# The last product turned round: rows of m held in the array, w_o streamed 512 columns wide, y stored by row

## The chip, the cores and the metric

One Trainium2 chip, all of its 8 cores, each running the same program on its own share of the data with no exchange between them. The time is that of the slowest core, in microseconds (us) on the device. Each core has TensorE (PE in the profile; PEld is its weight load), VectorE (DVE), ScalarE (ACT), GpSimd (POOL) and SyncE (SP), which here issues every DMA.

## The reference, cut to what matters

```python
def merge_out(x, y_c, y_s, g_c, g_s, w_conv_o, w_sb_o, w_o):
    m = (jax.nn.sigmoid(g_c) * jnp.einsum('btc,cd->btd', y_c, w_conv_o)
         + jax.nn.sigmoid(g_s) * jnp.einsum('bte,ed->btd', y_s, w_sb_o))
    return x + jnp.einsum('btd,de->bte', m, w_o)
```

Ahead of this stand an RMSNorm, one projection into ten sections of 1024 columns, a short convolution and an attention by stick-breaking over 8 heads. D_MODEL is 1024; a core has 128 prompt rows of its own and the 16 rows of one running stream. `merge_out` is the end of the layer, and its last line, `m W_o` plus the input, is what is changed. All is float32.

## The kernel before, in words

Activations lie turned: the 128 partitions hold 128 of the 1024 features, the free axis holds rows (tokens). A core's "own" rows are OW = 146 columns: 128 prompt rows, 2 that are not used at this point, and 16 rows of its stream. A product of own rows with a weight is done in 8 blocks of 128 output features; a block (`own_product`, line 451) is 8 matmuls over the contraction, with a 128x128 piece of the weight stationary and 146 columns streamed. In float32 each matmul shows as two instructions, so a block has 16. Blocks go by turns into two PSUM banks (`own_bank`); a block may begin when VectorE or ScalarE has emptied the bank of the block two before it (`own_out`).

Weights come through a ring of 8 slots of 128x1024 floats (512 KB each), one slot for one block, loaded by SP in the order of `plan.stream`. The load of item n waits until item n-8 has been used (`used`). The last sixteen items are the 8 blocks `("so", j)` of w_sb_o and the 8 blocks `("o", j)` of w_o, so the load of `("o", j)` is issued when the block `("so", j)` has been computed.

The end of the program, which the change touches:

- TensorE: 8 blocks `so`, then 8 blocks `o`. The first block `o` waits for `m_ok`.
- VectorE, for every block `so`: a product with the gate, which empties the bank (line 1139, `gate_s`), and an add that gives block j of m (line 1141, `q_then_m`, `m_ok`). For every block `o`: the add of the input x (line 1145, `y_conv`).
- ScalarE and GpSimd have no work there.
- SP: after the last load of w_o the stores of head 7 and three small outputs (lines 325 to 358), then for each block of y one store of 73 KB (line 361).

For keys and values the kernel already has products in float32r, a form that takes one pass instead of two: each operand is split in a high part (ScalarE, rounded) and a low part (the rest), and high*high, low*high and high*low are added up (lines 512 to 514). The tiles of those splits, `w_kv_hi`/`w_kv_lo` and `x_hi`/`x_lo`, are free at the end of the program. For the scores of samples, four heads are put side by side into four groups of 32 columns of the array (line 587).

Of the kernel before, what the change touches and what calls it, by code (L numbers as in the profile page):

```python
# [45 lines left out]
BANK = 512  # L46
EPS = 1e-6
# [56 lines left out]
class Plan:  # L104


    def __init__(self):
# [39 lines left out]
        self.add_own(*[("so", j) for j in range(KC)], *[("o", j) for j in range(KC)])  # L147
        self.stream += self.own[before:]
# [13 lines left out]
def build(nc, d):  # L162
    plan = Plan()
    with ExitStack() as ctx:
# [47 lines left out]
        x_sum = m1[:, :, :].rearrange("p k c -> p (k c)")[:, 0:WIDE]  # L212
        qsq, rq, rx = m1, gs, zs[:, :, :].rearrange("p h c -> p (h c)")[:, 0:WIDE]
# [27 lines left out]
        stored = sem("rest_stored")  # L241

# [49 lines left out]
        def raw(item):  # L292
            return w[:, slot(item), :]
# [20 lines left out]
        with nc.Block() as block:  # L314
            @block.sync
            def _(sp):
# [22 lines left out]
                for item in plan.stream[n:]:  # L339
                    if item[0] == "stores":  # L340

                        if item[1] >= 1:
                            store_head(item[1] - 1)
                        continue
                    load(n)
                    n += 1
                    if n == X_LOADS:

                        sp.wait_ge(own_full, 2)
                    if X_LOADS <= n < X_LOADS + KC:  # L350
                        sp.dma_start(x[:, n - X_LOADS, :], d["x"][n - X_LOADS]).then_inc(x_in[n - X_LOADS], 16)
# [12 lines left out]
                sp.wait_ge(stored, 16 * (3 + KC))  # L364
# [73 lines left out]
            def _(pe):  # L438
# [229 lines left out]
                for j in range(KC):  # L668
                    own_product(("o", j), lambda k: qn[:, k, :],
                                lambda k: pe.wait_ge(m_ok, k + 1) if j == 0 else None)  # L670

            @block.scalar
            def _(act):
# [200 lines left out]
                for h in range(HEADS):  # L874
# [20 lines left out]
                    if h in SAMPLE_HEADS:  # L895
                        copy_a_samples(SAMPLE_HEADS[h])

            @block.vector
            def _(dve):
# [214 lines left out]
                for h in range(HEADS):  # L1114
# [99 lines left out]
```

## Time and profile before

| | |
|---|---|
| median of 3 runs | 513.04 us (512.97 to 513.09) |
| profiled execution, first to last instruction, slowest core (7) | 483.2 us |
| the rest of the median, around that span | 29.8 us (513.04 - 483.2) |
| spans of the 8 cores | 466.2 to 483.2 us |
| TensorE busy | 464.1 us (96%) |
| VectorE, ScalarE, GpSimd busy | 295.8, 176.1, 106.0 us |

A time of its own is not given for the profiled execution beside its span, so the median stands for it, and changes of the span are added to the median. Busy shares are means over the whole program; what the change is worth is read from the last 35 us, in the timeline, where each row has the start, the length, the engine, the line, and in square brackets how long the engine stood idle before it and who ended that.

### The profile page before, as it was taken

To read this page: it belongs to the slowest core of one execution; us is meant where nothing else is said; L and a number is where in the kernel's file an instruction comes from. 1 tells how busy PE (TensorE), PEld (TensorE's weight loads), DVE (VectorE), ACT (ScalarE), POOL (GpSimd) and SP (SyncE) were. 2 spreads that over 40 slices of the span, in tenths; PEclk is the share of its full clock that TensorE was granted. 3 is DMA by queue.
4 is the path that set the end of the run, shared out by engine and by line. 5 is a ranking of instruction groups with operands and counts; after the bars stand their busy time and mean duration, and the time that the engine had idled before them with its cause. 6 is when DMAs were issued, how large, how long until landed. Compare 5 with 4: busy or idle time off the path is not lost.

```text
span 483.2 us, 7546 instructions; the slowest of 8 cores (466.2 to 483.2 us)
## 1 busy us (share of the span) xinstructions
PE 464.1 (96%) x3116; PEld 452.5 (94%) x3116; DVE 295.8 (61%) x387; ACT 176.1 (36%) x292; POOL 106.0 (22%) x84
## 2 busy tenths in 40 slices
PE   3998799979999999999999999999999999999997
PEld 3997699879999999999999999999999999999997
DVE  3457485997786468539639739739536854953221
ACT  2224335351443463354354354344236336231000
POOL 4027402881033022103203203203301220100000
PEclk9999988877888888889999999999999999999999
DMA  7999988645210700600430440461351151056681
GB/s 208 328 325 332 319 261 215 183 161 178 85 43 15 217 0 7 185 39 1 115 115 0 123 150 0 136 182 45 98 176 45 48 168 57 22 163 209 214 268 39
DMA packets 22258, 66.14 MB, mean 137 GB/s; under 512 B 3376, under 2 KB 6576, under 8 KB 22224
## 3 DMA queue, kind: packets, MB, share of 16 engines
q1 hardware_dynamic: 22224, 65.66, 43.9%
q8 instruction: 25, 0.41, 0.4%
q14 instruction: 9, 0.07, 0.1%
HBM read 63.72 MB, written 1.93 MB: 136 GB/s over the span
## 4 chain that ended last, share of the span: by engine, by line
PE 89%; DMA 5%; DVE 4%; issue 0%; SPq 0%; DVEq 0%
PE own_bank L451 34%; PE group L512 13%; PE group L514 13%; PE group L513 13%; DMA w_ring<-in_w_B 4%; PE own_bank L569 4%; PE group L533 3%; PE group L614 2%; DVE small L966 2%; DMA w_ring<-in_w_C 1%; DVE x L982 1%; PE group L554 1%; PE group L525 1%; PE group L524 1%; PE group L555 1%; PE group L556 1%
## 5 line engine op out<-in xcount | busy, mean ns | idle before, releaser
L451 PE MATMUL own_bank<-own_x_normed,w_ring 128*128 128x146 f32 (+1 forms) x992 | 142.3, 306 | 9.0 <-DVE small L970 2.6
L451 PEld LDWEIGHTS own_bank<-own_x_normed,w_ring 128*128 128x128 f32 x992 | 138.1, 206 | 11.5 <-issue 5.3
L512 PE MATMUL group<-x_hi,w_kv_hi 128*128 128x352 f32 x384 | 128.2, 334 | 0.0
L514 PE MATMUL group<-x_hi,w_kv_lo 128*128 128x352 f32 x384 | 127.1, 331 | 0.0
L513 PE MATMUL group<-x_lo,w_kv_hi 128*128 128x352 f32 x384 | 126.9, 331 | 0.0
L513 PEld LDWEIGHTS group<-x_lo,w_kv_hi 128*128 128x128 f32 x384 | 76.1, 198 | 0.0
L512 PEld LDWEIGHTS group<-x_hi,w_kv_hi 128*128 128x128 f32 x384 | 75.9, 198 | 0.0
L514 PEld LDWEIGHTS group<-x_hi,w_kv_lo 128*128 128x128 f32 x384 | 75.8, 197 | 0.0
L405 POOL TENSOR_TENSOR w_kv_lo<-w_ring,w_kv_hi 128x1024 fp32r<-128x1024 f32 x16 | 40.1, 2509 | 161.6 <-ACT w_kv_hi L724 161.6
L907 DVE RECIPROCAL k_rstd<-k_rstd 128x352 f32<-128x352 f32 x24 | 56.3, 2345 | 9.5 <-ACT k_rstd L676 9.5
L1025 DVE TENSOR_TENSOR k_lo<-k_squared,k_hi 128x352 fp32r<-128x352 f32 x24 | 12.5, 525 | 53.0 <-ACT k_hi L777 52.6
L428 POOL TENSOR_TENSOR k_lo<-k,k_hi 128x352 fp32r<-128x352 f32 x24 | 22.8, 948 | 93.6 <-ACT k_hi L802 93.6
L774 ACT ACTIVATE k_squared<-group,bias 128x352 f32<-128x352 f32 x24 | 13.3, 555 | 58.7 <-PE group L514 58.7
L793 ACT ACTIVATE v_turned<-group,bias 128x352 f32<-128x352 f32 x24 | 13.3, 555 | 56.6 <-PE group L514 56.6
L1065 DVE TENSOR_TENSOR_SCAN one_minus_beta<-one_minus_beta 128x1056 f32<-128x1056 f32 x8 | 18.9, 2358 | 19.6 <-ACT one_minus_beta L818 19.6
L1039 DVE SCALAR_TENSOR_TENSOR k<-k,qk_gain,k_rstd 128x352 f32<-128x352 f32 x24 | 28.7, 1195 | 0.8
L416 POOL TENSOR_TENSOR x_lo<-x,x_hi 128x1056 fp32r<-128x1056 f32 x8 | 20.1, 2535 | 28.6 <-ACT x_hi L737 28.6
L818 ACT ACTIVATE one_minus_beta<-group 128x1056 f32<-128x1056 f32 x8 | 8.4, 1052 | 37.0 <-PE group L557 37.0
L569 PE MATMUL own_bank<-a_turned,v 128*128 128x128 f32 x144 | 19.3, 284 | 0.0
L966 DVE SCALAR_TENSOR_TENSOR small<-conv_in,conv_taps,small 128x146 f32<-128x146 f32 x16 | 18.5, 1159 | 0.6
L569 PEld LDWEIGHTS own_bank<-a_turned,v 128*128 128x128 f32 x144 | 17.7, 195 | 1.1
L451 PE MATMUL own_bank<-y_conv,w_ring 128*128 128x146 f32 x128 | 17.7, 291 | 0.0
(138 smaller groups left out, 581.2 us busy)
## 6 DMA issues: line engine op xcount, KB each, us to landing
x<-in_x SPq DMA_DIRECT2D x8, 528.0 KB, 14.9
w_ring<-in_w_C SPq DMA_DIRECT2D x8, 512.0 KB, 8.6
w_ring<-in_w_h SPq DMA_DIRECT2D x8, 512.0 KB, 8.8
w_ring<-in_w_B SPq DMA_DIRECT2D x8, 512.0 KB, 8.7
w_ring<-in_w_z_c SPq DMA_DIRECT2D x8, 512.0 KB, 9.8
w_ring<-in_w_q SPq DMA_DIRECT2D x8, 512.0 KB, 15.3
w_ring<-in_w_k SPq DMA_DIRECT2D x8, 512.0 KB, 5.6
w_ring<-in_w_v SPq DMA_DIRECT2D x8, 512.0 KB, 7.6
```

The source lines that it names most:

```text
L405: pool.tensor_tensor(wl[:, m % 2, :, :], raw(item).rearrange("p (k e) -> p k e", k=KC), wh[:, m % 2, :, :].bitcast(F32), ALU.subtract).the ...
L416: pool.tensor_tensor(xl[:, k, :], x[:, k, :], xh[:, k, :].bitcast(F32), ALU.subtract).then_inc(x_lo, 1)
L428: pool.tensor_tensor(k_lo[:, cols], kn[:, h % 2, cols], k_hi[:, cols].bitcast(F32), ALU.subtract).then_inc(k_low, 1)
L451: mm = pe.matmul(o, raw(key)[:, k * P:(k + 1) * P], r, start=k == 0, stop=k == KC - 1)
L512: pe.matmul(o, wh[:, m % 2, k, :], xh[:, k, cols], start=k == 0, stop=False)
L513: pe.matmul(o, wh[:, m % 2, k, :], xl[:, k, cols], start=False, stop=False)
L514: mm = pe.matmul(o, wl[:, m % 2, k, :], xh[:, k, cols], start=False, stop=k == KC - 1)
L569: mm = pe.matmul(own_block(("pv", h))[:, 0:OWN], v[rows, h % 2, at_slot(t), :], at[rows, at_slot(t), :], start=t == 1, stop=t == 0)
L907: dve.reciprocal(r, r).then_inc(newton, 1)
L966: dve.scalar_tensor_tensor(out=tap[:, 0:OW], in0=src, scalar=wr, in1=tap[:, 0:OW], op0=ALU.mult, op1=ALU.add).then_inc(tap_ok, 1)
L1039: dve.scalar_tensor_tensor(out=kn[:, h % 2, cols], in0=kn[:, h % 2, cols], scalar=qk_g[:, 1:2], in1=rk[:, cols], op0=ALU.mult, op1=ALU.mul ...
L1065: dve.tensor_tensor_scan(young_first, young_first, young_first, 1.0, ALU.mult, ALU.bypass).then_inc(scanned, 1)
```

## The change

The product `o` is turned round. Rows of m become the stationary operand and w_o, loaded now as 8 pieces of 128 input features by 1024 output features, is streamed 512 columns at a time. For the 128 prompt rows there are two halves of 512 output columns in one PSUM group ("Y"); in each, for every k of 8, three float32r matmuls. The 16 stream rows (with 16 others beside them, 32 in all) go through four groups of 32 columns, each with 256 of the 1024 output columns, in plain float32, into the other PSUM group ("YS"); they stand between the matmuls of the first half. ScalarE makes the high parts of m and w_o (into `w_kv_hi` and `x_hi`), VectorE the low parts (into `w_kv_lo` and `x_lo`), inside its loop over the blocks `so`. The input x is loaded once more, by row (`x_rows` 512 KB, `x_small_rows` 128 KB), ahead of the first piece of w_o. The output is added in pieces of 512, 256 (stream rows), 256 and 256 columns and stored by row.

```diff
@@ SP
+                    if item == ("o", 0):
+
+                        block_full(sp, ("co", HEADS - 1))
+                        sp.dma_start(x_rows, d["x_rows"]).then_inc(rows_in, 16)
+                        sp.dma_start(x_small_rows, d["x_small_rows"]).then_inc(rows_in, 16)
                     load(n)
...
-                for j in range(KC):
-                    block_read(sp, ("o", j))
-                    sp.dma_start(d["y"][:, j, :], yc[:, j, :]).then_inc(stored, 16)
+                sp.wait_ge(y_ok, 1)
+                sp.dma_start(d["y"][:, 0:BANK], y_rows[:, 0:BANK]).then_inc(stored, 16)
+                sp.wait_ge(y_ok, 2)
+                sp.dma_start(d["y_small"], y_small_rows).then_inc(stored, 16)
+                for n in range(2):
+                    sp.wait_ge(y_ok, 3 + n)
+                    cols = slice(BANK + n * NARROW, BANK + (n + 1) * NARROW)
+                    sp.dma_start(d["y"][:, cols], y_rows[:, cols]).then_inc(stored, 16)
@@ TensorE
-                for j in range(KC):
-                    own_product(("o", j), lambda k: qn[:, k, :],
-                                lambda k: pe.wait_ge(m_ok, k + 1) if j == 0 else None)
+                group_free(pe, "Y")
+                group_free(pe, "YS")
+                for half in range(2):
+                    o, cols = group("Y")[:, half * BANK:(half + 1) * BANK], slice(half * BANK, (half + 1) * BANK)
+                    for k in range(KC):
+                        if half == 0:
+                            pe.wait_ge(m_ok, k + 1)
+                            loaded(pe, ("o", k))
+                            for j in range(GROUP):
+                                rows = slice(j * QROWS, (j + 1) * QROWS)
+                                mm = pe.matmul(group("YS")[rows, 0:NARROW], qn[:, k, OW - QROWS:OW],
+                                               raw(("o", k))[:, j * NARROW:(j + 1) * NARROW],
+                                               start=k == 0, stop=k == KC - 1, skip_group_check=True)
...
+                            pe.wait_ge(w_o_hi, k + 1)
+                            pe.wait_ge(m_low, k + 1)
+                        pe.matmul(o, mh[:, k, :], w_oh[:, k, cols], start=k == 0, stop=False)
+                        pe.matmul(o, ml[:, k, :], w_oh[:, k, cols], start=False, stop=False)
+                        if half == 0:
+                            pe.wait_ge(w_o_lo, k + 1)
+                        mm = pe.matmul(o, mh[:, k, :], w_ol[:, k, cols], start=False, stop=k == KC - 1)
+                    mm.then_inc(full, 1)
@@ ScalarE
+                def m_and_w_o_high(k):
+
+                    act.wait_ge(m_ok, k + 1)
+                    act.activation(mh[:, k, :], qn[:, k, 0:OWN], ACT.Copy).then_inc(m_high, 1)
+                    loaded(act, ("o", k))
+                    act.activation(w_oh[:, k, :], raw(("o", k)), ACT.Copy).then_inc(w_o_hi, 1)
+
+                for k in range(KC):
+                    m_and_w_o_high(k)
@@ VectorE
+                def m_lower(k):
+                    dve.wait_ge(m_high, k + 1)
+                    dve.tensor_tensor(ml[:, k, :], qn[:, k, 0:OWN], mh[:, k, :].bitcast(F32), ALU.subtract).then_inc(m_low, 1)
+
+                def w_o_lower(k):
+                    dve.wait_ge(w_o_hi, k + 1)
+                    dve.tensor_tensor(w_ol[:, k, :], raw(("o", k)), w_oh[:, k, :].bitcast(F32), ALU.subtract).then_inc(w_o_lo, 1)
+
                 for j in range(KC):
                     key = ("so", j)
                     block_full(dve, key)
@@
                     dve.tensor_tensor(qn[:, j, :], gs[:, j, :], m1[:, j, :], ALU.add).then_inc(m_ok, 1)
-                for j in range(KC):
-                    key = ("o", j)
-                    block_full(dve, key)
-                    dve.tensor_tensor(yc[:, j, :], own_block(key)[:, 0:OW], xr[:, j, HALO:XO], ALU.add).then_inc(block_out(key), 1)
+                    if j >= 1:
+                        m_lower(j - 1)
+                    if j >= 3:
+                        w_o_lower(j - 3)
+                m_lower(KC - 1)
+                for k in range(KC - 3, KC):
+                    w_o_lower(k)
+                dve.wait_ge(rows_in, 32)
+                group_full(dve, "Y", 1)
+                dve.tensor_tensor(y_rows[:, 0:BANK], group("Y")[:, 0:BANK], x_rows[:, 0:BANK], ALU.add).then_inc(y_ok, 1)
+                dve.tensor_tensor(y_small_rows, group("YS")[:, 0:NARROW], x_small_rows, ALU.add).then_inc(y_ok, 1)
+                group_full(dve, "Y", 2)
+                for n in range(2):
+                    cols = slice(BANK + n * NARROW, BANK + (n + 1) * NARROW)
+                    dve.tensor_tensor(y_rows[:, cols], group("Y")[:, cols], x_rows[:, cols], ALU.add).then_inc(y_ok, 1)
```

`mh`, `ml`, `w_oh`, `w_ol` are names for the tiles `w_kv_hi`, `w_kv_lo`, `x_hi`, `x_lo`. What stands on VectorE at the first blocks `so` before, each row with the semaphores it waits for:

```order
L1139 TENSOR_TENSOR gate_s<-own_bank0,gate_s 128x146 [waits own_block_out1,own_block_out0,own_block_full]
L1141 TENSOR_TENSOR q_then_m<-gate_s,m_of_conv 128x146 [waits own_block_out0]
L1139 TENSOR_TENSOR gate_s<-own_bank1,gate_s 128x146 [waits own_block_out0,own_block_out1,own_block_full]
L1141 TENSOR_TENSOR q_then_m<-gate_s,m_of_conv 128x146 [waits own_block_out1]
L1139 TENSOR_TENSOR gate_s<-own_bank0,gate_s 128x146 [waits own_block_out0,own_block_full]
```

And what stands there after, from the second block `so` to the fifth (L1198 and L1200 are the old L1139 and L1141):

```order
L1198 TENSOR_TENSOR gate_s<-own_bank1,gate_s 128x146 [waits own_block_out0,own_block_out1,own_block_full]
L1200 TENSOR_TENSOR q_then_m<-gate_s,m_of_conv 128x146 [waits own_block_out1]
L1187 TENSOR_TENSOR w_kv_lo<-q_then_m,w_kv_hi 128x128 [waits m_hi_ok]
L1198 TENSOR_TENSOR gate_s<-own_bank0,gate_s 128x146 [waits own_block_out0,own_block_full]
L1200 TENSOR_TENSOR q_then_m<-gate_s,m_of_conv 128x146 [waits own_block_out0]
L1187 TENSOR_TENSOR w_kv_lo<-q_then_m,w_kv_hi 128x128 [waits m_hi_ok]
L1198 TENSOR_TENSOR gate_s<-own_bank1,gate_s 128x146 [waits own_block_out0,own_block_full]
L1200 TENSOR_TENSOR q_then_m<-gate_s,m_of_conv 128x146 [waits own_block_out1]
L1187 TENSOR_TENSOR w_kv_lo<-q_then_m,w_kv_hi 128x128 [waits m_hi_ok]
L1191 TENSOR_TENSOR x_lo<-w_ring,x_hi 128x1024 [waits w_o_hi_ok]
L1198 TENSOR_TENSOR gate_s<-own_bank0,gate_s 128x146 [waits own_block_out1,own_block_out0,own_block_full]
```

Between the gate products, which empty the banks, there are now the low parts of m (from the second block) and of w_o (from the fourth), each behind a semaphore of ScalarE. On TensorE, the end of the blocks `so` and the first blocks `o` before:

```order
L451 MATMUL own_bank1<-silu_z_then_y_s,w_ring 128x146 [waits own_block_out1,w_in7]
L451 MATMUL own_bank1<-silu_z_then_y_s,w_ring 128x146 x7
L451 MATMUL own_bank0<-q_then_m,w_ring 128x146 [waits m_ok,own_block_out0,w_in0]
L451 MATMUL own_bank0<-q_then_m,w_ring 128x146 [waits m_ok] x7
L451 MATMUL own_bank1<-q_then_m,w_ring 128x146 [waits own_block_out1,w_in1]
L451 MATMUL own_bank1<-q_then_m,w_ring 128x146 x7
```

And after, the same place with the first two k of the first half (L472 is the old L451):

```order
L472 MATMUL own_bank1<-silu_z_then_y_s,w_ring 128x146 [waits own_block_out1,w_in7]
L472 MATMUL own_bank1<-silu_z_then_y_s,w_ring 128x146 x7
L699 MATMUL group1<-w_ring,q_then_m 32x256 [waits m_ok,w_in0,group_out1,group_out0]
L699 MATMUL group1<-w_ring,q_then_m 32x256 x3
L706 MATMUL group0<-x_hi,w_kv_hi 128x512 [waits m_lo_ok,w_o_hi_ok]
L707 MATMUL group0<-x_hi,w_kv_lo 128x512
L710 MATMUL group0<-x_lo,w_kv_hi 128x512 [waits w_o_lo_ok]
L699 MATMUL group1<-w_ring,q_then_m 32x256 [waits w_in1,m_ok]
L699 MATMUL group1<-w_ring,q_then_m 32x256 x3
L706 MATMUL group0<-x_hi,w_kv_hi 128x512 [waits m_lo_ok,w_o_hi_ok]
```

Each k of the first half goes from the whole array to four column groups and back; the second half has the three wide matmuls alone.

## Rows read from the trace of the kernel before

**Rows 1.** Spans of the cores, with the mean granted clock of TensorE.

```profile
core 4: 466.2 us, clock 0.996
core 7: 483.2 us, clock 0.936
```

**Rows 2.** Page: chain of work that ended last, by engine.

```profile
PE 89%; DMA 5%; DVE 4%; issue 0%; SPq 0%; DVEq 0%
```

**Rows 3.** Timeline of core 7: start, us, engine, line, xcount [idle before].

```profile
450.73 2.32 SPq L321 DMA_DIRECT2D w_ring<-in_w_o  x2
...
456.73 0.31 DVE L1139 TENSOR_TENSOR gate_s<-own_bank,gate_s 128x146 f32<-128x146 f32 x1 [1.34 <-PE own_bank L451]
457.07 0.31 DVE L1141 TENSOR_TENSOR q_then_m<-gate_s,m_of_conv 128x146 f32<-128x146 f32 x1
458.72 0.31 DVE L1139 TENSOR_TENSOR gate_s<-own_bank,gate_s 128x146 f32<-128x146 f32 x1 [1.34 <-PE own_bank L451]
...
464.51 16.11 PE L451 MATMUL own_bank<-q_then_m,w_ring 128*128 128x146 f32 x128
464.71 0.31 DVE L1139 TENSOR_TENSOR gate_s<-own_bank,gate_s 128x146 f32<-128x146 f32 x1 [1.34 <-PE own_bank L451]
...
480.65 0.31 DVE L1145 TENSOR_TENSOR y_conv<-own_bank,own_x 128x146 f32<-128x146 f32 x1 [1.69 <-PE own_bank L451]
```

**Rows 4.** DMA issues begun in 450:452 and in 464:466: KB, us to landing.

```profile
w_ring<-in_w_o SPq DMA_DIRECT2D x1, 512.0 KB, 6.6
...
w_ring<-in_w_o SPq DMA_DIRECT2D x1, 512.0 KB, 5.1
```

**Rows 5.** Busy time by stretch, core 7; last columns: PEclk, DMA share, GB/s.

```profile
450.50:454.50 4.00, 4.00 (x34) 4.00 (x33) 1.24 (x4) 0.00 (x0) 0.00 (x0) 1.00 0.97 324
454.50:458.50 4.00, 4.00 (x34) 4.00 (x33) 1.24 (x4) 0.00 (x0) 0.00 (x0) 1.00 1.03 299
```

**Rows 6.** Single lines: duration in ns, min/median/max.

```profile
L724 ACT ACTIVATE w_kv_hi<-w_ring x16: 1044/1047/1052, 104.4 to 381.7; 128x1024 fp32r<-128x1024 f32 x16
...
L810 ACT ACTIVATE q_hi<-q_then_m x8: 298/310/312, 148.7 to 393.6; 128x128 fp32r<-128x128 f32 x8
...
L1046 DVE TENSOR_TENSOR q_lo<-q_then_m,q_hi x8: 282/282/284, 150.3 to 396.3; 128x128 fp32r<-128x128 f32 x8
...
L1068 DVE TENSOR_TENSOR beta<-beta,one_minus_beta x8: 1257/1257/1261, 160.5 to 433.1; 128x1055 f32<-128x1055 f32 x8
```

**Rows 7.** Timeline of TensorE: float32r matmuls, the first and last of seven.

```profile
396.39 0.33 PE L512 MATMUL group<-x_hi,w_kv_hi 128*128 128x352 f32 x1
...
397.36 0.33 PE L512 MATMUL group<-x_hi,w_kv_hi 128*128 128x352 f32 x1
```

**Rows 8.** Timelines of TensorE: column groups, the matmuls behind them, a plain run.

```profile
429.49 1.09 PE L587 MATMUL group<-w_ring,q_then_m 128*32 128x512 f32 x8
430.37 0.25 PE L589 MATMUL group<-k_samples,q_then_m 128*32 128x16 f32 x8
...
430.55 0.52 PE L451 MATMUL own_bank<-own_x_normed,w_ring 128*128 128x146 f32 x2
...
464.51 0.66 PE L451 MATMUL own_bank<-q_then_m,w_ring 128*128 128x146 f32 x4
```

**Rows 9.** Issues to landing, and two adds: count | busy, mean ns.

```profile
out_y<-y_conv SPq DMA_DIRECT2D x1, 73.0 KB, 1.7
...
out_k_small<-k_samples SPq DMA_DIRECT2D x1, 128.0 KB, 3.4
...
L1025 DVE TENSOR_TENSOR k_lo<-k_squared,k_hi 128x352 fp32r<-128x352 f32 x24 | 12.5, 525 | 53.0 <-ACT k_hi L777 52.6
...
L1145 DVE TENSOR_TENSOR y_conv<-own_bank,own_x 128x146 f32<-128x146 f32 x8 | 2.5, 310 | 13.1 <-PE own_bank L451 13.1
```

**Rows 10.** TensorE behind waits: timeline of core 4, stretches of core 7.

```profile
88.06 2.25 PE L451 MATMUL own_bank<-own_x_normed,w_ring 128*128 128x148 f32 x16 [2.55 <-DVE small L970]
...
103.95 4.26 PE L451 MATMUL own_bank<-own_x_normed,w_ring 128*128 128x148 f32 x21 [4.84 <-DVE small L970]
...
104.00:108.00 4.00, 1.96 (x9) 1.87 (x9) 3.86 (x5) 1.33 (x2) 3.32 (x2) 0.70 0.50 168
108.00:112.00 4.00, 4.00 (x23) 4.00 (x23) 2.35 (x7) 1.33 (x2) 0.39 (x1) 0.66 0.16 46
```

More of the change, by code:

```diff
@@ L46 @@
 BANK = 512
+NARROW = D // GROUP
 EPS = 1e-6
@@ L146, in __init__ @@
         before = len(self.own)
-        self.add_own(*[("so", j) for j in range(KC)], *[("o", j) for j in range(KC)])
-        self.stream += self.own[before:]
+        self.add_own(*[("so", j) for j in range(KC)])
+        self.use("YS", 1)
+        self.use("Y", 2)
+        self.stream += self.own[before:] + [("o", k) for k in range(KC)]
         self.loads = [s for s in self.stream if s[0] != "stores"]
@@ L212, in build @@
         x_sum = m1[:, :, :].rearrange("p k c -> p (k c)")[:, 0:WIDE]
+        w_oh, w_ol = xh[:, :, 0:D], xl[:, :, 0:D]
+        mh, ml = wh[:, 0, :, :], wl[:, 0, :, :]
+        x_rows = yc[:, :, :].rearrange("p k c -> p (k c)")[:, 0:D]
+        x_small_rows = xr[:, :, :].rearrange("p k c -> p (k c)")[:, 0:NARROW]
+        y_rows = u[:, :, :].rearrange("p k c -> p (k c)")[:, 0:D]
+        y_small_rows = xo[:, :, :].rearrange("p k c -> p (k c)")[:, 0:NARROW]
         qsq, rq, rx = m1, gs, zs[:, :, :].rearrange("p h c -> p (h c)")[:, 0:WIDE]
@@ L241, in build @@
         stored = sem("rest_stored")
+        rows_in, m_high, m_low = sem("x_rows_in"), sem("m_hi_ok"), sem("m_lo_ok")
+        w_o_hi, w_o_lo, y_ok = sem("w_o_hi_ok"), sem("w_o_lo_ok"), sem("y_rows_ok")
         def pieces_of(g):
@@ L1168 @@
         same["w_" + name] = blocks[n * KC:(n + 1) * KC]
-    for name, w in (("co", w_conv_o), ("so", w_sb_o), ("o", w_o)):
+    for name, w in (("co", w_conv_o), ("so", w_sb_o)):
         same["w_" + name] = by_block(w[0])
+    same["w_o"] = np.ascontiguousarray(w_o[0]).reshape(KC, P, D)
     prompt = x_prompt[0]
@@ L1186 @@
         cv = cache_v[0, c].reshape(CT, P, pairs, 2, HD).transpose(2, 1, 3, 0, 4).reshape(pairs, P, 2 * CT * HD)
-        maps.append({**same, "x": np.ascontiguousarray(wide.T).reshape(KC, P, WIDE), "x_own": by_part(narrow),
+        x_small_rows = np.zeros((GROUP, QROWS, NARROW), np.float32)
+        x_small_rows[:, QROWS - DS:] = x_sample[c].reshape(DS, GROUP, NARROW).transpose(1, 0, 2)
+        maps.append({**same, "x_rows": np.ascontiguousarray(own), "x_small_rows": x_small_rows.reshape(P, NARROW), "x": np.ascontiguousarray(wide.T).reshape(KC, P, WIDE), "x_own": by_part(narrow),
                      "visible": visible, "state": by_part(state_conv[0, c]),
@@ L1201 @@
     rows = lambda a: a.transpose(2, 1, 0).reshape(a.shape[2], D)
-    y_prompt = np.concatenate([rows(o["y"])[:OWN] for o in out])[None]
-    y_sample = np.stack([rows(o["y"])[SAMP:] for o in out])
+    y_prompt = np.concatenate([o["y"] for o in out])[None]
+    y_sample = np.stack([o["y_small"].reshape(GROUP, QROWS, NARROW)[:, QROWS - DS:].transpose(1, 0, 2).reshape(DS, D) for o in out])
     k_meta, v_meta = out[-1]["k_small"].transpose(2, 1, 0)[DS:], out[-1]["v_small"][DS:]
```

6 lines of the change are left out of this document (4 added, 2 removed).

## The prediction, made before the changed kernel was run

> **What bounds the kernel now.** I read the spans of the cores first: core 7 is the slowest with 483.2 us, and it sets the time [rows 1]. The chain that ended last is TensorE for 89% [rows 2]. Then the timeline of its last 35 us [rows 3]. Eight blocks `so` end one every 1.995 us (VectorE's first row behind each starts at 456.73, 458.72, ..., 464.71). The eight blocks `o` follow without a gap, 464.71 to 480.65, 15.94 us. TensorE never waits in either product, and VectorE stands idle 1.34 us of each 2.0. After the last block 483.2 - 480.65 = 2.55 us remain: one add of 0.31, a store that lands in 1.7 [rows 9], and 0.54 for issue and the closing wait. So whatever lengthens TensorE's sequence here, or puts a wait into it, is paid in full.
>
> **The change, term by term** (times on core 7's clock).
>
> *First term: a wait inside the blocks `so`.* ScalarE and VectorE run in program order. ScalarE does m high 0, w_o high 0, m high 1, w_o high 1 and so on; VectorE must do m low 1 before it may empty the bank of block `so` 3. So the bank of block 3 depends on m high 1, this on w_o high 0, and this on the landing of the first piece of w_o. That load is issued at 450.73 as before [rows 3] and took 6.6 us [rows 4]: it would land at 457.3. But 640 KB (0.655 MB) of input rows are now queued right ahead of it, and the DMA engines are full there: share 0.97 and 1.03, 324 and 299 GB/s [rows 5]. 0.655 MB at some 310 GB/s is 2.1 us, so it lands at 459.4. Then:
> - w_o high 0: 1.05, to 460.5; m high 1: 0.31, to 460.85; m low 1: 0.28, to 461.2 [rows 6], with some 0.04 for each hand-over; gate product of block 3: 0.31, to 461.55 [rows 3].
> - TensorE wants that bank for block 5 when block 4 is done, at 458.72 [rows 3]. It waits 2.8 to 2.9 us.
>
> VectorE is then behind. Block 5 ends at 463.55. Meanwhile VectorE adds block 3 of m (0.31) and waits for m high 2, which stands behind w_o high 1. The second piece lands 0.524 MB / 0.3 = 1.75 us after the first, at 461.15; high to 462.2, m high to 462.55, m low to 462.85. Low part of w_o, 128x1024: by the 128x1055 row of 1257 ns [rows 6], scaled, 1.23 us, to 464.1; gate product of block 4 to 464.45. TensorE waits 0.9 for its bank. From here one round of VectorE is 0.31 + 0.31 + 0.28 + 1.23 and hand-overs, 2.25 us against TensorE's 2.0, so block 7 waits another 0.25. Sum: 2.9 + 0.9 + 0.25 = about 4.1 us. Bounds: if the extra rows cost the load nothing, the first wait is 0.8 and the sum 2.0; if the loads slow one another as at the worst (2.8 us later), 4.9. I take 4.1 because the engines show no free share.
>
> Is the rest late too? The last piece of w_o is issued when block 7 ends (468.7) and lands some 5.1 to 5.5 later [rows 4], its high part is ready at 475.1, its low part at 476.4. TensorE comes to k = 7 at 468.7 + 7 x 1.41 = 478.6 by the next term. Hidden, with about 2 us of cover; with the fast price below the cover is nearly nothing, but no gain either.
>
> *Second term: the product itself.* Removed: 128 instructions, 15.94 us. Added wide matmuls, 48 of 512 columns in float32r. No row has this width. Seven starts of 352 columns are 0.97 us apart over six steps, 0.161 us each [rows 7], at a granted clock of full 2.4 GHz, where 352 columns in one pass are 0.147. So 512 columns are 0.213 + 0.003 to 0.014; scaled in full it would be 0.235. I take 0.22: 48 x 0.22 = 10.6 us (bounds 10.4 and 11.3).
> Added small groups, 8 of 4 matmuls of 256 columns in float32, two passes each. The four column groups run side by side: eight instructions of 512 columns start at 429.49 and the next form follows at 430.37 [rows 8], 0.88 us, of which each pass is 0.44. So 256 columns are 0.44 for both passes. The way back to the whole array costs more: from 429.49 to 430.55 is 1.06, 0.18 more than the passes, of which the 16-column forms need a few hundredths; and the second matmul behind it starts at 0.52 - 0.29 = 0.23 us after the first, where a plain run has (0.66 - 0.29)/3 = 0.124 [rows 8]. With some hundredths on the way in, 0.31 a visit. 8 x (0.44 + 0.31) = 6.0 us. Bounds: 0.45 and 0.85 a visit, 3.6 and 6.8.
> The Trainium skill, "TensorEngine Tiling (Array Packing)", section "Key Properties", says that a change of the tiling mode, and not only of the tile, drains TensorE. This speaks against the change, which switches 16 times; the rows agree in kind, and by a free switch the sum would be the rival B below.
> Together 10.6 + 6.0 = 16.6 against 15.94: +0.6 (bounds -1.9 and +2.2). The product is no gain: one pass instead of two, but three products and the switches.
>
> *Third term: the end.* Behind the last matmul now stand two adds of 256 columns in turn. From 146 columns at 310 ns and 352 at 525 [rows 9], 256 are 0.42; two with a hand-over are 0.87 instead of 0.31. The store is 128 KB instead of 73. It is bounded by 1.7 us below and the 3.4 of a 128 KB store above, which had a load ahead of it [rows 9]; nearest is the 73 KB one, alone as well, and I take 2.0. 0.56 + 0.3 = +0.85, bounds +0.5 and +2.2. The add of the first half and the stream rows lie under the second half's 24 matmuls (5.3 us), and cost nothing; without that cover they would cost 1.1.
>
> Stores of head 7 follow the last load on SP as before and are done before y: nothing. ScalarE's and VectorE's own work costs only through the banks, which the first term holds.
>
> **Sum:** 4.1 + 0.6 + 0.8 = 5.5, so the span is 483.2 + 5.5 = 488.7, and by the same step the median 513.04 + 5.5 = 518.5 us. A change within 0.2% (1.0 us) could hardly be told from none.
>
> **Rivals.**
> - A, the forecast: 518.5.
> - B, switching the column groups is free when they are followed by wide streams. Speaks for it: the 0.23 us may be the load of a full-width weight that was not yet fetched. Against: every row behind such a form shows it. The product is then 3.6 + 10.6 = 14.2, -1.7 in place of +0.6: 516.2.
> - C, the clock. A wait of TensorE of 2.9 us may lower its granted clock. On core 4 it stayed at full through 2.55 us of waiting and fell after 4.84; on core 7 it fell in a stretch with 2.0 us idle, to means of 0.70 and 0.66 from 0.81 over 8 us [rows 10], 1.0 us of full clock lost there and 1.7 if it is 1.2 in place of 2.4 GHz for as long. Part of that hides, as slower blocks give VectorE time to catch up (up to the 1.15 us of the later waits). 518.5 + 0.6 to 1.7, about 519.6. The Trainium skill, "TensorE: Matmul & The Clock Gate", Part 1, says likewise that the array's clock halves once the engine has stood idle and comes back under work.
> - D, the extra rows don't hold the first piece up (they pass beside it, or other cores have left the memory by then). First term 2.0: 516.4.
> - E, the other side: the first piece of w_o comes before VectorE needs what hangs on it. For block 5 not to wait, the bank of block 3 must be empty at 458.7, so the piece must have landed by 456.6, 0.7 us sooner than before and 2.8 sooner than I forecast. With a free switch too the sum is 0 - 1.7 + 0.5 = -1.2: 511.8. Against it: the load took 6.6 us and now has more ahead of it.
> - F, float32r at two passes for these operands, as float32: 48 x 0.43 = 20.6, +10: 528. The 0.161 us of 352 columns speak against it.
>
> **How the numbers follow.** A 0.46, C 0.17, B 0.16, D 0.12, E 0.04, F 0.02; 0.03 for what I don't see. Predicted is A's 518.5. The range must take in B and D (516.2, 516.4), and both together with a cheap end, 2.0 - 1.7 + 0.5 = +0.8 (513.8), only in part; above it C (520.2) and the upper bounds of the terms. 514.5 to 521.5. Faster by over 0.2% is E, 0.04; within 0.2% is B with D at their best, 0.05; slower 0.91.
>
> **What the profile after would show.** Right: the first load of w_o lands near 459.4 on a core that runs as core 7 does; TensorE waits about 3 us, once, for a bank in block `so` 5, released by VectorE, which itself was waiting for ScalarE and this for the load; smaller waits in blocks 6 and 7. From the first small group to the last wide matmul 16.6 us, rounds of the first half 1.4 us, of the second 0.66. About 3.4 us from the last matmul to the end. Wrong, if TensorE goes through the blocks `so` without a wait (first term), if a round of the first half takes 1.1 (second), or if TensorE waits inside the first half, which would mean that ScalarE's and VectorE's splits are later than I have them. What would upset all of it: a slowest core whose clock or whose loads stand differently from core 7's here, as the cores' spans differ by 17 us.

## The result, and the profile after

The changed kernel takes 515.42 us (median of 10 runs, 513.86 to 530.41), the kernel before took 513.06 us in the same series (10 runs, 511.94 to 524.04). The ratio is 1.0048, with a 95% interval of 1.0032 to 1.0064: slower by 2.36 us by the medians, where 5.5 had been forecast. The sign and the chain of events were as foretold; the move is less than half as large. (Executions of one kernel fall into groups some per cent apart, as the cores of one die or of both take longer at a lower granted clock; the ratio uses the fast group alone.)

The profiled execution after took 514.94 us, 1.8 us more than its span. First the spans of the cores:

```profile
core 1: 467.3 us, clock 0.996
...
core 4: 513.1 us, clock 0.878
...
core 7: 512.9 us, clock 0.875
```

Core 7 before had a span of 483.2 us at a clock of 0.936 [rows 1]. That is not a difference of 30 us made by the change. The profiled execution of before ran at a higher clock than the runs that were timed; profiled again (below), before has a span of 510.2 us and takes 511.94. So only some 1.8 us lie around the span, not 29.8, and cores must be compared at one clock. The chain is TensorE's as it was [rows 2]:

```profile
PE 87%; DMA 7%; DVE 5%; issue 0%; ACT 0%; SPq 0%; DVEq 0%
```

**The last stage on core 7, after.** Its timeline (start, us, engine, line, xcount, idle before in brackets), which answers to [rows 3]; L1198 is the gate product, L942 and L1187 split m, L944 splits w_o:

```profile
469.04 12.27 PE L472 MATMUL own_bank<-silu_z_then_y_s,w_ring 128*128 128x146 f32 x80
...
471.86 18.57 SPq L332 DMA_DIRECT2D w_ring<-in_w_o  x8
...
480.66 1.06 ACT L944 ACTIVATE x_hi<-w_ring 128x1024 fp32r<-128x1024 f32 x1 [7.89 <-DMA w_ring<-in_w_o]
481.62 0.29 ACT L942 ACTIVATE w_kv_hi<-q_then_m 128x128 fp32r<-128x128 f32 x1
...
481.94 0.29 DVE L1187 TENSOR_TENSOR w_kv_lo<-q_then_m,w_kv_hi 128x128 fp32r<-128x128 f32 x1 [4.73 <-ACT w_kv_hi L942]
482.15 0.30 DVE L1198 TENSOR_TENSOR gate_s<-own_bank,gate_s 128x146 f32<-128x146 f32 x1
...
482.60 7.47 PE L472 MATMUL own_bank<-silu_z_then_y_s,w_ring 128*128 128x146 f32 x48 [1.29 <-DVE gate_s L1198]
...
490.00 0.73 PE L699 MATMUL group<-w_ring,q_then_m 128*32 128x256 f32 x8
...
490.66 0.55 PE L706 MATMUL group<-x_hi,w_kv_hi 128*128 128x512 f32 x1
...
491.67 0.74 PE L699 MATMUL group<-w_ring,q_then_m 128*32 128x256 f32 x8
...
508.53 0.43 PE L710 MATMUL group<-x_lo,w_kv_hi 128*128 128x512 f32 x1
...
509.31 0.43 PE L710 MATMUL group<-x_lo,w_kv_hi 128*128 128x512 f32 x1
509.79 0.76 DVE L1215 TENSOR_TENSOR conv_in<-group,y_conv 128x256 f32<-128x256 f32 x2 [5.21 <-PE group L710]
510.24 0.81 SPq L382 DMA_DIRECT2D out_y<-conv_in  x2
```

Read it from the wait upwards. TensorE ends five blocks (80 matmuls) at 481.31 and waits 1.29 us for the bank that the gate product empties; VectorE had waited 4.73 us for ScalarE's high part of m; ScalarE stood in w_o's high part, and had waited 7.89 us for the first load. From its landing (480.66) to block 5 (482.60) it is 1.94 us; 2.15 were forecast. This is the foretold chain, link by link. But 80 matmuls take 12.27 us, 2.45 a block and not 2.0: the last stage ran at a granted clock of 0.81 (last columns: PEclk, DMA share, GB/s; this stretch holds the wait):

```profile
476.00:484.00 8.00, 6.71 (x45) 6.49 (x44) 2.22 (x7) 2.88 (x5) 0.00 (x0) 0.81 1.00 327
```

At that clock TensorE reaches block 5 481.31 - 471.86 = 9.45 us after the first load is issued, where at full clock it was 458.72 - 450.73 = 7.99 [rows 3]. So a load of up to 9.45 - 1.94 = 7.5 us costs nothing, and at full clock one of up to 6.0. The loads, on core 7 (answering to [rows 4]):

```profile
w_ring<-in_w_o SPq DMA_DIRECT2D x1, 512.0 KB, 8.8
own_x<-in_x_small_rows SPq DMA_DIRECT2D x1, 128.0 KB, 8.9
```

Over the eight cores the first load took 7.1 us in the mean (5.5 to 8.8), before 5.55 (4.7 to 6.6). At the clock of 0.81 three cores (loads of 6.2, 5.5 and 6.4 us) have no wait, three (8.1, 8.8, 8.8) have 0.9 to 1.6 in all.

**At full clock, in the same execution.** Cores 0 and 1 had it up to the end. Core 1:

```profile
430.75 9.14 PE L472 MATMUL own_bank<-silu_z_then_y_s,w_ring 128*128 128x146 f32 x72
...
431.95 15.26 SPq L332 DMA_DIRECT2D w_ring<-in_w_o  x8
...
438.26 1.06 ACT L944 ACTIVATE x_hi<-w_ring 128x1024 fp32r<-128x1024 f32 x1 [5.31 <-DMA w_ring<-in_w_o]
...
440.21 2.23 PE L472 MATMUL own_bank<-silu_z_then_y_s,w_ring 128*128 128x146 f32 x16 [0.32 <-DVE gate_s L1198]
...
442.62 4.23 PE L472 MATMUL own_bank<-silu_z_then_y_s,w_ring 128*128 128x146 f32 x32 [0.18 <-DVE gate_s L1198]
...
446.78 0.64 PE L699 MATMUL group<-w_ring,q_then_m 128*32 128x256 f32 x8
...
448.25 0.64 PE L699 MATMUL group<-w_ring,q_then_m 128*32 128x256 f32 x8
...
461.62 0.40 PE L710 MATMUL group<-x_lo,w_kv_hi 128*128 128x512 f32 x1
...
463.01 0.40 PE L710 MATMUL group<-x_lo,w_kv_hi 128*128 128x512 f32 x1
```

A load of 6.3 us and still waits: block 5 and 6 start late. The blocks `so` are some 1.0 us longer in all than in the kernel before, on core 0 (load 6.7 us) some 1.8. A round of the first half is 1.47 us (448.25 - 446.78; forecast 1.41), six wide matmuls take 1.39, so 0.232 each. From the first matmul of a stage to the end it is 37.6 us on core 1 and 38.6 on core 0; before, at this clock, 34.6 to 34.9. So where the clock is the one that I reckoned with, the change costs 2.9 and 3.9 us, with first loads 2 us shorter than the 8.7 that I forecast.

### The profile page after: what moved, and what is told of

Its sections match the earlier page's. It is cut to its first block, busy times and chain, and to the rows that moved or that the text cites. A ratio compares the mean times of both kernels' runs of the same rounds, so it can differ in the third digit from the quotient of the medians.

```text
span 513.1 us, 7550 instructions; the slowest of 8 cores (467.3 to 513.1 us)
## 1 busy us (share of the span) xinstructions
PE 487.5 (95%) x3100; PEld 466.6 (91%) x3100; DVE 304.0 (59%) x399; ACT 186.0 (36%) x308; POOL 107.4 (21%) x84
## 4 chain that ended last, share of the span: by engine, by line
PE 87%; DMA 7%; DVE 5%; issue 0%; ACT 0%; SPq 0%; DVEq 0%
PE own_bank L472 29%; PE group L533 13%; PE group L534 13%; PE group L535 13%; PE own_bank L590 4%; DMA w_ring<-in_w_B 4%; PE group L554 4%; DVE small L1017 2%; PE group L635 2%; DMA w_ring<-in_w_o 2%; DMA w_ring<-in_w_C 1%; DVE x L1033 1%; PE group L706 1%; PE group L575 1%; PE group L699 1%; PE group L546 1%
## 5 line engine op out<-in xcount | busy, mean ns | idle before, releaser
L472 PE MATMUL own_bank<-own_x_normed,w_ring 128*128 128x146 f32 (+1 forms) x992 | 141.7, 305 | 14.6 <-DVE small L1021 7.4
L472 PEld LDWEIGHTS own_bank<-own_x_normed,w_ring 128*128 128x128 f32 x992 | 137.3, 205 | 17.0 <-issue 10.8
L533 PE MATMUL group<-x_hi,w_kv_hi 128*128 128x352 f32 x384 | 132.7, 345 | 0.0
L535 PE MATMUL group<-x_hi,w_kv_lo 128*128 128x352 f32 x384 | 131.7, 343 | 0.0
L534 PE MATMUL group<-x_lo,w_kv_hi 128*128 128x352 f32 x384 | 131.7, 343 | 0.0
L533 PEld LDWEIGHTS group<-x_hi,w_kv_hi 128*128 128x128 f32 x384 | 80.7, 210 | 0.0
L534 PEld LDWEIGHTS group<-x_lo,w_kv_hi 128*128 128x128 f32 x384 | 80.7, 210 | 0.0
L535 PEld LDWEIGHTS group<-x_hi,w_kv_lo 128*128 128x128 f32 x384 | 80.6, 210 | 0.0
L590 PE MATMUL own_bank<-a_turned,v 128*128 128x128 f32 x144 | 21.4, 305 | 0.0
L590 PEld LDWEIGHTS own_bank<-a_turned,v 128*128 128x128 f32 x144 | 19.7, 214 | 1.2
L472 PE MATMUL own_bank<-silu_z_then_y_s,w_ring 128*128 128x146 f32 x128 | 19.9, 326 | 0.5 <-DVE gate_s L1198 0.5
L472 PEld LDWEIGHTS own_bank<-silu_z_then_y_s,w_ring 128*128 128x128 f32 x128 | 19.3, 222 | 1.0 <-issue 0.8
```

Source lines behind the costliest of these rows:

```text
L472: mm = pe.matmul(o, raw(key)[:, k * P:(k + 1) * P], r, start=k == 0, stop=k == KC - 1)
L533: pe.matmul(o, wh[:, m % 2, k, :], xh[:, k, cols], start=k == 0, stop=False)
L534: pe.matmul(o, wh[:, m % 2, k, :], xl[:, k, cols], start=False, stop=False)
L535: mm = pe.matmul(o, wl[:, m % 2, k, :], xh[:, k, cols], start=False, stop=k == KC - 1)
L590: mm = pe.matmul(own_block(("pv", h))[:, 0:OWN], v[rows, h % 2, at_slot(t), :], at[rows, at_slot(t), :], start=t == 1, stop=t == 0)
```

## The experiments

**Before, profiled again.** The first question was which stage the timed runs have.

> The kernel before, unchanged, profiled once more beside the others. My theory: the prediction was worked out at the full clock of the profiled execution (span 483.2 us, 1.00 in the last 35 us), while the timed executions run their last stage at 0.81; there a block of the product o takes 2.40 us and the stage from the first block so to the end about 41 us instead of 34.7. It expects a span near 511 us on the slowest core, blocks of 2.40 us and a granted clock of 0.81 in the last 40 us on most cores. The rival, that 29.8 us of the median lie outside the span, expects a span near 483 us again and blocks of 2.00 us.

The kernel is the one before, unchanged. Its slowest core is core 2 with a span of 510.2 us. Its timeline and a row of stretches (PEclk third from the end):

```profile
469.09 19.46 PE L451 MATMUL own_bank<-silu_z_then_y_s,w_ring 128*128 128x146 f32 x128
...
488.37 19.34 PE L451 MATMUL own_bank<-q_then_m,w_ring 128*128 128x146 f32 x128
...
507.75 0.31 DVE L1145 TENSOR_TENSOR y_conv<-own_bank,own_x 128x146 f32<-128x146 f32 x1 [2.08 <-PE own_bank L451]
```

```profile
488.00:507.00 19.00, 19.00 (x129) 19.00 (x128) 2.79 (x9) 0.00 (x0) 0.00 (x0) 0.81 0.32 105
```

The last stage runs at 0.81: a block takes 2.40 us, the product 19.14 (from the end of the last block `so` to the end of the last block `o`), the stage 510.2 - 469.1 = 41.1. On the other seven cores, all at 0.81, it takes 41.1 to 41.9. The rival, 29.8 us outside the span, falls. This was to be seen in the first trace already, on another core than the slowest (core 0 of before, 440 to 450 us):

```profile
440.00:450.00 10.00, 10.00 (x69) 10.00 (x68) 2.65 (x9) 0.00 (x0) 0.00 (x0) 0.81 0.90 250
```

**Rows loaded behind w_o.** Theory: the extra 640 KB ahead of w_o delay its first piece. Rival: the load is slow anyway.

```
-                    if item == ("o", 0):
-                        block_full(sp, ("co", HEADS - 1))
-                        sp.dma_start(x_rows, ...)        # 512 KB
-                        sp.dma_start(x_small_rows, ...)  # 128 KB
...
+                block_full(sp, ("co", HEADS - 1))        # behind the last piece of w_o
+                sp.dma_start(x_rows, ...)
+                sp.dma_start(x_small_rows, ...)
```

> Changed kernel, but the two loads of x by row are issued behind the eight loads of w_o. Theory (the rows' 640 KB, queued ahead of the first piece of w_o, delay it by 1.5 to 2 us, and that makes most of TensorE's wait for the bank in block so 5): the first load of w_o takes 5 to 6.6 us again instead of 5.5 to 8.8, and the wait in the blocks so falls from 0 to 1.7 us to under 0.4 on every core at the 0.81 clock; the slowest cores gain 1.0 to 1.5 us, time near 514.2. Rival (the spread of that load comes from other cores' traffic, not from these rows): the waits stay at up to 1.5 us and the time at 515.4.

Timeline and issue to landing on core 1, the slowest:

```profile
469.07 19.46 PE L470 MATMUL own_bank<-silu_z_then_y_s,w_ring 128*128 128x146 f32 x128
...
471.79 17.10 SPq L332 DMA_DIRECT2D w_ring<-in_w_o  x8
...
476.26 1.06 ACT L942 ACTIVATE x_hi<-w_ring 128x1024 fp32r<-128x1024 f32 x1 [3.46 <-DMA w_ring<-in_w_o]
```

```profile
w_ring<-in_w_o SPq DMA_DIRECT2D x1, 512.0 KB, 4.4
```

First loads take 4.4 to 6.1 us, and TensorE passes all 128 matmuls in 19.46 us on every core, as before. The stage is 42.3 to 42.5 us: 1.2 to 1.4 more than before, 1.6 less than core 7 after, at the same start (469.07, 469.09, 469.04). The time is 513.55 us (7 runs, 512.9 to 514.5) against 512.11 for the kernel before on this chip (11 runs, 500.79 to 514.44; the changed kernel itself was not timed here). The order of the loads makes the wait; the product and the end make the rest. The rival falls. Loading the rows late has a price elsewhere: with them queued behind it, the last piece of w_o takes 6.3 to 7.2 us on seven cores, where in the changed kernel it took 4.5 to 5.7. Here the cover hides that.

**Low parts later.** The low part of m and of w_o need not stand ahead of the gate products.

```
-                    if j >= 1:
-                        m_lower(j - 1)
...
+                        m_lower(j - 3)
```

> Changed kernel, but VectorE makes the low part of m three blocks later, together with that of w_o, so that the bank of block so 3 no longer hangs on the first load of w_o; the loads of x by row stay where they are. Theory (VectorE's program order turns a late load into a wait of TensorE): the wait in block so 5 goes although the load is as late as before, 0.3 us or less of waiting in all at the 0.81 clock, the slowest cores gain 1.0 to 1.5 us, about 514.2. Rival (the wait has another cause, as VectorE being too slow for the round): TensorE still waits 0.8 to 1.6 us in blocks 5 to 7.

Core 2, whose first load took 8.9 us (L1191 is the low part of w_o):

```profile
481.13 1.06 ACT L944 ACTIVATE x_hi<-w_ring 128x1024 fp32r<-128x1024 f32 x1 [8.37 <-DMA w_ring<-in_w_o]
...
482.22 1.22 DVE L1191 TENSOR_TENSOR x_lo<-w_ring,x_hi 128x1024 fp32r<-128x1024 f32 x1 [2.41 <-ACT x_hi L944]
483.36 0.30 DVE L1198 TENSOR_TENSOR gate_s<-own_bank,gate_s 128x146 f32<-128x146 f32 x1
...
487.10 2.66 PE L472 MATMUL own_bank<-silu_z_then_y_s,w_ring 128*128 128x146 f32 x16 [0.63 <-DVE gate_s L1198]
```

On seven cores the wait is gone, with loads of up to 8.4 us. On core 2 it has only moved: the gate product now stands behind the low part of w_o, and blocks 6 and 7 wait 1.26 us. The time, 514.53 us (6 runs, 512.82 to 530.36), is 2.4 us above before's on the same chip, as the changed kernel's is on its own: not measurably better, where 1.0 to 1.5 us had been expected. A place in program order was part of the cause, as the theory has it, but the load stays late.

**The column groups together.** Theory: each of the eight switches between column groups and the whole array costs, and 32 small matmuls in a row cost one switch.

```
-                            for j in range(GROUP): ...   # 4 small matmuls in each k
...
+                    if half == 0:                        # behind the first half's k loop
+                        for k in range(KC):
+                            for j in range(GROUP): ...
```

> Changed kernel, but the 32 small matmuls of the stream rows stand together between the two halves of the wide product, so TensorE changes between whole array and column groups twice instead of 16 times. Theory (each visit costs 0.3 us of switching besides its passes): 7 of 8 visits' switching goes, the product falls by 2.0 to 2.3 us, from 19.6 to about 17.4 us at the 0.81 clock and from 17.2 to 15.0 at full, time near 513.2. Rival (the round of 1.45 us is passes and weight loads that do not depend on the order): the product stays within 0.5 us of 19.6.

The groups together take 0.58 us for each k, with the ways in and out, in place of 0.87 (both at 0.81). But the product hardly got shorter: TensorE now runs ahead of the splits, which the small matmuls had covered. Core 2, its chief wait in the product (us in total, times, longest; L1192 is the low part of w_o):

```profile
PE group L703 <- DVE x_lo L1192: 2.0, 1, 2.0
```

From the first matmul of the product to the end of the last it is 19.0 to 20.0 us on six cores, 18.1 on core 0 and 21.5 on core 2, where the changed kernel has 19.75 at this clock; 17.4 had been expected. The time is 514.69 us (7 runs, 512.94 to 515.02), not the 513.2 expected. The switch is real, and some 2 us of the product (8 x 0.29); but without the small matmuls TensorE comes to the last wide matmuls of the first half 8 x 0.87 = 7.0 us sooner, more than the "about 2 us" of cover that I had reckoned, and the waits eat the gain.

**All three.** On another chip, where before took 487.75 us (11 runs, 484.74 to 490.27), with the three edits above together.

> All three edits of the first round: rows loaded late, low part of m late, small groups together between the halves. In the first round the groups put together took the cover away from the splits, and TensorE waited in the first half for the low part of w_o. Theory: the last piece of w_o can't land before 5 us after the last block so, and its splits need 2.3 us more, so the first half's wide matmuls (8 x 0.79 = 6.3 us at the 0.81 clock) still wait 0.3 to 1.5 us although all loads are early; the wait in the blocks so is 0.3 or less. Product 17.9 to 19.2 us. Rival (that wait came only from late first loads): no wait in the first half, product 17.5.

488.51 us (3 runs, 486.95 to 492.0). No core waits in the blocks `so`; in the product the waits for the splits remain, up to 3.3 us for ScalarE's high part of w_o, and it takes 18.1 to 21.9 us. So the cover is what is missing, and the rows loaded behind w_o no longer come free: the last piece of w_o takes 5.5 to 7.3 us, against 4.0 to 5.9 in the kernel with the groups together alone, and on core 7 TensorE waits until 1.3 us after it has landed.

**Another order of the product.** k outermost, both halves in it, the small groups at the end; rows early as in the change.

```
-                for half in range(2):
-                    for k in range(KC): ...
+                for k in range(KC):
+                    for o, cols in halves: ...           # 6 wide matmuls a round
+                for k in range(KC):
+                    for j in range(GROUP): ...           # 32 small ones, last
```

> Changed kernel in another order on TensorE: k outermost, six wide matmuls (both halves) for each k, then all 32 small matmuls together at the end, whose time hides the adds and stores of the prompt rows. Loads and splits as in the changed kernel. Theory: 48 x 0.263 + 8 x 0.58 = 17.3 us for the product at the 0.81 clock with no wait for splits (a round takes 1.58 us, so the last is wanted 11 us after the last block so), and an end of 2.8 us in place of 3.4; so 2.9 us less than the changed kernel, near 512.2 to 512.5, level with the kernel before; the waits in the blocks so stay, 0 to 1.7 us. Rival (two PSUM banks by turns, or the splits, cost as much as the switches saved): product above 18.5, time above 514.

488.19 us (8 runs, 487.11 to 503.23), level with before as expected. First loads took 7.0 to 9.0 us, the first four blocks ran at full clock, and block 5 grew to 3.2 to 5.7 us; the wide part of the product went through without a wait, in 11.3 to 12.0 us. The gain in the product is eaten by the wait ahead of it.

**That order, with rows and low parts late.**

> The order of the last kernel, with the rows loaded behind w_o and the low part of m three blocks later as well. Theory: no wait over 0.3 us in the blocks so on any core, product 17.3 us and end 2.8 at the 0.81 clock, 39.7 us from the first block so to the end against 41.1 before: 1.4 us faster than the kernel before, near 511. Rival (the waits come back elsewhere, for splits that now come later): TensorE waits over 0.5 us in the product, and the time is that of the kernel before or above.

485.34 us (8 runs, 483.25 to 486.45) against 487.75: 2.4 us faster than before. No core waits in the blocks `so` or in the product.

**Another 512 KB ahead of w_o** (the change, with the rows loaded twice).

```
+                        sp.dma_start(y_rows, d["x_rows"]).then_inc(rows_in, 16)
```

> Changed kernel with one more load of 512 KB (x by row a second time, into the free space of conv_in) queued ahead of the first piece of w_o. Theory (what is queued ahead delays the first piece, and TensorE waits once it is later than about 7.6 us at the 0.81 clock, that is four blocks of 2.40 us less the 2.0 us from landing to the freed bank): the first load takes 1.5 to 2 us longer than in the changed kernel, 7.5 to 10.5 us; every core waits in block so 5, by its load's time less 7.6 us, 0.3 to 3 us. Rival (the load's time is set by the other cores' traffic): 5.5 to 8.8 us as before, with waits on about half of the cores.

493.44 us (3 runs, 493.26 to 493.95), 5.7 more than before. Timeline and stretches of core 1:

```profile
454.76 3.21 PE L473 MATMUL own_bank<-silu_z_then_y_s,w_ring 128*128 128x146 f32 x21
...
460.53 1.06 ACT L945 ACTIVATE x_hi<-w_ring 128x1024 fp32r<-128x1024 f32 x1 [9.93 <-DMA w_ring<-in_w_o]
...
462.47 3.78 PE L473 MATMUL own_bank<-silu_z_then_y_s,w_ring 128*128 128x146 f32 x16 [4.51 <-DVE gate_s L1199]
```

```profile
452.00:456.00 4.00, 4.00 (x34) 4.00 (x33) 1.06 (x4) 0.00 (x0) 0.00 (x0) 0.97 1.03 292
456.00:460.00 4.00, 1.96 (x14) 1.71 (x12) 0.00 (x0) 0.00 (x0) 0.00 (x0) 0.81 0.91 282
460.00:464.00 4.00, 1.53 (x6) 1.56 (x7) 1.05 (x5) 2.73 (x5) 0.00 (x0) 0.65 0.98 373
```

Again 1.94 us from the landing to the block. First loads take 7.0 to 9.9 us, and every core waits. The granted clock goes to 0.81 ahead of the wait, as it does on this chip without any wait too, and to a mean of 0.65 in the stretch where the wait ends; 16 matmuls take 3.78 us behind it, and not the 2.4 of 0.81: what rival C had described, for a wait of 4.5 us.

Core 6 of this execution is the case that the prediction had worked out: full clock, and a first load of 8.7 us, queued behind more than in the change.

```profile
435.85 10.28 PE L473 MATMUL own_bank<-silu_z_then_y_s,w_ring 128*128 128x146 f32 x80
...
438.27 18.32 SPq L332 DMA_DIRECT2D w_ring<-in_w_o  x8
...
446.97 1.06 ACT L945 ACTIVATE x_hi<-w_ring 128x1024 fp32r<-128x1024 f32 x1 [7.82 <-DMA w_ring<-in_w_o]
...
448.92 2.42 PE L473 MATMUL own_bank<-silu_z_then_y_s,w_ring 128*128 128x146 f32 x16 [2.79 <-DVE gate_s L1199]
...
452.00 4.23 PE L473 MATMUL own_bank<-silu_z_then_y_s,w_ring 128*128 128x146 f32 x32 [0.66 <-DVE gate_s L1199]
```

```profile
435.00:445.00 10.00, 10.00 (x80) 9.76 (x79) 2.48 (x11) 0.31 (x1) 0.00 (x0) 1.00 0.78 272
```

TensorE waits 2.79 and 0.66 us (2.8 to 2.9, 0.9 and 0.25 were forecast), and the blocks `so` end 4.2 us late, of which some 0.4 is a clock of 0.81 in and behind the first wait. So at full clock a first load of 8.7 us costs what the first term says. At 0.81 the same load, 8.8 us on cores 2 and 7 of the changed kernel, costs 1.5 and 1.6 us.

**Once more, on a third chip:** before, the changed kernel and the fastest, in one series.

> The kernel before, a third profile, beside the two runs below. Theory: from the first block so to the end it takes 41.1 us on a core at the 0.81 clock and 34.7 at the full one; nothing in between but a change of clock on the way. Rival (the length of that stage varies from chip to chip by itself): a value outside 34.6 to 41.9.

> The changed kernel as it is, timed again. Theory (what the change costs depends on the clock of the last 45 us): if this chip runs its last stage at 0.81, 1.5 to 3 us slower than before, as first timed; if it runs it at the full clock, 3.5 to 6 us slower, since VectorE's wait for the load is then 1.6 us less hidden by TensorE's four blocks, and the product gains less from one pass. Rival (the cost is the same at either clock): 2.4 us slower, within 0.8, either way.

> The kernel with all edits moved (k outermost, small groups last, rows behind w_o, low part of m late), a second time. Theory: 1.3 to 2.5 us faster than before at the 0.81 clock, about nothing to 1.0 faster where the last stage is at the full clock (so block to end 34.3 against 34.7). Rival (its lead of 2.4 us on the other chip was the chip's clock, not the kernel): within 0.5 us of before or above it.

Medians: before 511.45 us (12 runs, 501.61 to 513.7), changed 514.63 (6 runs, 504.76 to 515.51), fastest 511.0 (7 runs, 499.7 to 526.15). By them the fastest leads by 0.5 us only, which is what the rival said. But they mix times near 500 and near 512 us, in other shares for each kernel:

| | near 500 us | near 512 us, median |
|---|---|---|
| before | 501.61 to 502.39 (4 runs) | 512.27 (8) |
| changed | 504.76 (1) | 515.34 (5) |
| fastest | 499.70 (1) | 510.56 (4; two more at 521 and 526) |

Like compared with like, the change costs 2.6 and 3.1 us, and the fastest gains 2.4 and 1.7, each lower value from one execution. That is within what was expected for the clock of 0.81 (1.5 to 3 slower, 1.3 to 2.5 faster) but for the 3.1. Before's stage takes 41.1 to 41.8 us on all eight cores. In the changed kernel's trace, all at 0.81, loads of 5.2 to 7.3 us leave no wait, 7.7 leaves 0.35, 8.0 to 8.2 leave 1.0 to 1.1, 8.6 to 8.8 leave 1.45: the threshold of 7.5 us that core 7 gave. Of the fastest kernel, core 7's span and timeline:

```profile
core 7: 510.0 us, clock 0.883
```

```profile
470.90 19.46 PE L468 MATMUL own_bank<-silu_z_then_y_s,w_ring 128*128 128x146 f32 x128
...
490.07 0.55 PE L694 MATMUL group<-x_hi,w_kv_hi 128*128 128x512 f32 x1
...
502.89 4.41 PE L704 MATMUL group<-w_ring,q_then_m 128*32 128x256 f32 x64
```

No wait; the wide part 12.8 us, the 32 small matmuls 4.41 (0.55 for each k), the stage 510.0 - 470.9 = 39.1 where before has 41.1: the 2.0 us agree with the gain of 1.7 to 2.4.

## Why the prediction was right in its course and wrong in its size

- **What bounds it.** Right: TensorE's sequence in the last 35 to 44 us sets the end, and each wait in it was paid. Wrong: that core 7's stage, as profiled, is the one that is timed. "By the same step the median" carried a stage at full clock over to runs that have it at 0.81.
- **First term, 4.1 us: the step that failed.** The mechanism is shown: moved rows, no wait. The first load took 8.8 us on core 7, where 8.7 was forecast, and the way from landing to block was nearly right (1.94 for 2.15). (The delay is less well known: 7.1 us in the mean is 1.6 more than before's 5.55 at mostly full clock and 1.8 more than the 5.3 with the rows late, but 2.6 more than the 4.5 of before profiled again; 2.1 was forecast.) The term failed because it set this against blocks of 2.0 us. The work of ScalarE and VectorE doesn't slow with TensorE's clock (w_o's high part takes 1.06 us and the way from landing to block 1.94 or 1.95 at either), so blocks of 2.4 us give 1.5 us of slack to the first wait, and 0.4 more to the second. Measured: 0 to 1.6 us at 0.81 by the load's time; at full clock 1.0 and 1.8 with loads of 6.3 and 6.7 us, and some 4 with 8.7 in the run with the rows twice. My own steps, with 9.45 us in place of 7.99 and 2.4 in place of 2.0, give 1.4 and 0.5, so 1.9. One size was wrong beside the clock: a round of VectorE takes 1.9 us when its inputs are there, not 2.25, so the third wait of 0.25 comes at neither clock.
- **Second term, +0.6.** At full clock the product is 17.2 us against 15.95, +1.2: a wide matmul takes 0.232 us, not 0.22 (48 of them: 0.6 us), the visit 0.76 against 0.75. The 352 columns scaled in full, 0.161 x 512 / 352 = 0.234, would have had it; 0.22 was a choice between two values, and the wrong one. At 0.81 both sides grow, but not equally: 48 x 0.263 + 8 x 0.87 = 19.6 against 19.14, +0.44. Close to the +0.6 there by luck: two errors that cancel. The Trainium skill, "TensorEngine Tiling (Array Packing)", section "Key Properties", has a change of mode drain TensorE; the traces agree, with 0.87 us for each k apart and 0.55 to 0.58 together.
- **Third term, +0.85.** 3.2 to 3.3 us from the end of the last matmul to the end, near the 3.4 forecast; before had 2.5 to 2.7 in the timed stage on seven cores of eight (3.2 on the other): +0.7.
- **The sum at 0.81:** for core 7, 1.6 + 0.44 + 0.7 = 2.7, and its stage went from 41.1 to 43.9; for a core without a wait 1.2. The measured 2.36 lies between; in both profiled executions of the changed kernel the slowest core is one that waits (0.9 and 1.0 us in all).
- **"Hidden, with about 2 us of cover"** held in the change itself. With the groups moved away the waits came at once.
- **Rivals.** B (free switch) falls by the 0.3 us for each k. D (rows don't delay the load) falls by the first experiment. That B's 516.2 and D's 516.4 are nearer the result than A's 518.5 is luck. C didn't happen in the change (waits up to 1.3 us, clock at 0.81 throughout), but for the wait of 2.9 us that was forecast it would have been the likelier course: of six waits of 2.5 to 3.1 us in block 5 (four with the halves together, two with the rows twice) five were followed by half the full clock for a time, as were all of 3.6 us and more, and none of 1.6 or less. E would have needed a load of under 6.0 us at full clock, 7.5 at 0.81: three cores had that, the slowest not. F falls by 0.232 us for 512 columns.
- **Open:** no series timed the changed kernel with its last stage at full clock against before likewise. The two cores at full clock lost 2.9 and 3.9 us with short loads. Core 6 with the rows twice, with its load of 8.7 us, has a stage of 41.0 us against 34.7, 6.2 more; but that kernel queues 512 KB more, and only that one core had such a load with so little of the half clock.

## What to carry to other kernels

Before a sum is made from a profiled execution, compare its span with the timed median: 29.8 us unaccounted for meant another clock, and one look at the granted clock of the same stage on every core would have shown 0.81 on two of them. A slower TensorE shrank the waits that came from loads and from the other engines (4.2 us to 1.6 for a first load of 8.7 to 8.8), so a wait has to be priced at the clock of the timed runs, as slack between two times counted from one event (here 9.45 against 8.8 + 1.94). And a new load put ahead of a pressing one on the same queue cost it about its bytes at the rate of the full engines (1.6 to 2.6 us for 2.1 reckoned); put behind, it still slowed the last piece by 1 to 2 us, which was free only where there was cover.

## What the runs showed of the hardware

- The last stage ran at 0.81 on most cores, within one execution beside cores at full clock; blocks of float32 went from 2.00 to 2.40 us. The Trainium skill, "TensorE: Matmul & The Clock Gate", Part 1, describes such a limit of 13/16, set for a die when three or more of its cores run dense matmuls; 13/16 is 0.81, and the trace agrees in the level. It differs in the reach: the page has the whole die fall, while in the changed kernel's execution cores 0 and 1 kept full clock and cores 2 and 3 of their die did not; here the measurement decides. In the traces the level comes and goes for pairs, 0 and 1, 2 and 3, 4 and 5, 6 and 7: in the first trace of before 0 and 1 fell to 0.81 at 438 us, and the other six stayed at full.
- float32r with 512 columns takes 0.232 us at full clock and 0.263 at 0.81: a factor of 1.13, where the clock's and the float32 block's is 1.20 to 1.23. At 0.81 of 2.4 GHz, 0.263 us is one column a cycle; at full clock the engine stays short of that (0.232 for 0.213), as with 352 columns (0.161 for 0.147).
- A wait of 4.5 us halved the granted clock behind it, and so did most waits of 2.5 to 3.1 us and one of 2.0 us (groups together, core 2, at 0.81); waits of up to 1.3 us in the changed kernel did not.
- VectorE and ScalarE took the same time at either clock of TensorE: 0.30 us for the gate product, 1.06 for w_o's high part.
